# Hybrid mixer step, recurrence output: the eight value products of a job ahead of its eight state products

## Chip, cores and metric

The kernel runs as one program on the 8 cores of a Trainium2 chip, two dies of four cores. Each core works on its own part of the batch and none waits for another. The metric is device time in microseconds (us) of the slowest core. TensorE (PE in the rows) multiplies, VectorE (DVE), ScalarE (ACT) and GpSimd (POOL) do the rest, SyncE (SP) issues part of the DMAs.

## The reference, cut to what matters

One step of a two-layer backbone. Each layer normalises its input, feeds four token mixers from one projection, merges them with gates, projects, and ends in a SwiGLU FFN. The change lies in mixer B, a gated linear recurrence in chunks of 32 tokens, run forward and backward:

```python
scores = jnp.einsum("bhntk,bhntsk,bhnsk->bhnts", qc, decay, kc)
o_intra = jnp.einsum("bhnts,bhnsv->bhntv", scores, vc)
...
o_inter = jnp.einsum("bhntk,nbhkv->bhntv", qc * jnp.exp(bcum), s_starts)
o = (o_intra + o_inter).transpose(0, 2, 3, 1, 4).reshape(B, L, H, v.shape[-1])
```

`o_intra` is the part of the output that comes from the tokens nearby (scores times values), `o_inter` the part that comes from the running state. Four heads of 64 channels, 8192 latent and 8192 context tokens in all, 2048 tokens per core.

## The kernel before

A core keeps its 2048 tokens in four groups of 512 (`g`). The program of each engine is written out by hand, one list of calls per layer (`pe_first`, `pe_second` for TensorE), and every engine runs its list in order; semaphores (`S[...]`) couple them. A wait stands in the queue ahead of the instruction that needs it, so it holds all that is behind it on that engine.

Mixer B is cut into 16 jobs per layer: two pairs of heads (`p`), two directions (`dr`), four groups (`g`). A job's tensors are double buffered by `J % 2`. On TensorE a job consists of

- `pe_F`, `pe_Q` (through `pe_z`, L788): the projections, eight matmuls of 128x512 each;
- `pe_SC` (L938): the scores, 32 small matmuls; VectorE masks them into `PT` (L3058);
- `pe_TR` (L891): four transposes of the keys, which ScalarE copies to `khT` (L1935);
- `pe_KV` (L917): eight matmuls `khT` by `v_tm`, 128 rows by 64 columns of weights, 64 columns streamed; from them VectorE makes the states (`ring`, L2910) and ScalarE their bf16 copy `Sb` (L1947, L1948);
- `pe_out` (L943 to L964): the output, this change's place.

`pe_out` works in PSUM bank 6, 512 columns for the job's 512 tokens, partitions 0 to 63 for the first head of the pair and 64 to 127 for the second (`hh`). The bank is cut into four tiles of 128 tokens. For every tile it issues two value products (weights `v_tm`, 128 rows by 64 columns, streaming 128 columns of `PT`) and then two state products (weights `Sb`, 64 rows by 64 columns, streaming 128 columns of `qt`), which add to the same columns. A value product has start=True, so it overwrites its place; the state product behind it has start=False and adds. All waits of a job stand ahead of its first matmul: both halves of `PT`, `Sb`, `qt`, and that bank 6 has been read for the job before. `out` is signalled by the last matmul.

Who waits for `out`: ScalarE (`act_oacc`, L2011) or, in the second direction of a pair, VectorE (`dve_oadd`, L3026) takes bank 6 into `o_acc`; GpSimd (`pool_qt`, L4354) and VectorE (`dve_pt`) need it before they write the buffers `qt` and `PT` of the job after next.

Around mixer B the lists hold the other mixers: A (convolution as small matmuls, L999, its statistics L1010, and a store and reload through DRAM by SyncE, L4822), C and D, and modulation vectors (L829). Behind them come the gates (L1094, L1108), the output projection (L1783) and the FFN (L788, L1825), where nothing changes.

Of the kernel before, what the change touches and what calls it, by code (L numbers as in the profile page):

```python
# [213 lines left out]
def second(J):  # L214
    return J % 8 >= 4
# [684 lines left out]
def tile_of(J, i):  # L900

    return i if JOBS[J][1] == 0 else 3 - i
# [40 lines left out]
def pe_out(K, l, J):  # L943
    pe, S = K.pe, K.S
    p, dr, g = JOBS[J]
    pe.wait_ge(S["pt"], (l, J, 0))
    pe.wait_ge(S["pt"], (l, J, 1))
    pe.wait_ge(S["sb"], (l, J))
    pe.wait_ge(S["qt"], (l, J))
    if J:  # L950
        pe.wait_ge(S["oadd" if second(J - 1) else "oacc"], (l, J - 1))
    elif l:
        pe.wait_ge(S["ln"], ((l, "m"), 3))
    for n in range(4):
        tile = tile_of(J, n)
        tsl = slice(tile * 128, tile * 128 + 128)
        for hh in range(2):
            hp = slice(64 * hh, 64 * hh + 64)
            pe.e.matmul(K.ps[6][hp, tsl], lhsT=K.v_tm[:, g * 4 + tile, p * 128 + 64 * hh:p * 128 + 64 * hh + 64], rhs=K.PT[J % 2][:, hh, tile, :],  # L959
                        start=True, stop=False)  # L960
        for hh in range(2):
            hp = slice(64 * hh, 64 * hh + 64)
            i = pe.e.matmul(K.ps[6][hp, tsl], lhsT=K.Sb[J % 2][hp, n, :], rhs=K.qt[J % 2][hp, tsl], start=False, stop=True)  # L963
    i.then_inc(*S["out"].up((l, J)))  # L964


# [145 lines left out]
def pe_first(K, l):  # L1112
# [23 lines left out]
    pe_SC(K, 0, 1)  # L1136
    pe_TR(K, 0, 1)
    pe_out(K, 0, 0)
    pe_KV(K, 0, 1)
    pe_AG(K, 0, 0)  # L1140
    pe_AV(K, 0, 0)
    pe_out(K, 0, 1)
    pe_F(K, 0, 3)
    pe_TR(K, 0, 2)
# [27 lines left out]
    pe_KV(K, 0, 3)  # L1172
    pe_F(K, 0, 7)
    pe_out(K, 0, 2)
    pe_mod(K, 0, 5)
    pe_SC(K, 0, 3)
# [3888 lines left out]
```

## Time and profile before

| | us |
|---|---|
| median of 3 runs | 2308.26 |
| range | 2305.96 to 2598.2 |
| the profiled execution | 2308.42 |
| its span, slowest core | 2307.3 |
| its spans over all cores | 2290.1 to 2307.3 |

The rows below are of core 3, the slowest. Times of the trace start with the span. The mixers of the first layer lie from about 60 to 386 us, those of the second from about 1195 to 1480 us. Matmuls are pipelined: the time given with one is from its start to its modelled end, so the distance between two starts says what one costs in a row of several.

### The profile page before, as it was taken

The page shows a single profiled execution, that of the slowest core. Times are in us where ns is not written, and L with a number is a line of the kernel's source. Part 1 is how long each engine was busy: PE and PEld are TensorE (multiplying, and loading weights), DVE is VectorE, ACT ScalarE, POOL GpSimd, SP SyncE. Part 2 cuts the span into 40 slices and gives each one's busy share as a digit, 9 for nine tenths or more (in the row PEclk, how much of TensorE's full clock was granted, in tenths as well). Part 3 has the DMA queues.
Part 4 walks back from the last instruction along what each step waited for, and adds up shares of the span by engine and source line. Part 5 has one row for each costly group of instructions (what it writes and reads, how often), then busy time and mean ns, then how long its engine had stood idle before and what let it go on. Part 6 is the DMA issues. An engine that isn't in the chain of part 4 may idle for free.

```text
span 2307.3 us, 37672 instructions; the slowest of 8 cores (2290.1 to 2307.3 us)
## 1 busy us (share of the span) xinstructions
PE 2135.8 (93%) x13360; PEld 1018.2 (44%) x13360; DVE 1107.6 (48%) x1618; ACT 815.8 (35%) x1246; POOL 479.4 (21%) x653
## 2 busy tenths in 40 slices
PE   1698789999998999999999998999999899999997
PEld 0355444444443444444444554444444344444443
DVE  1545577993345222212255667799434622221226
ACT  2787664222224110011148877422222411001111
POOL 1323220004434000000143433000443400000011
PEclk8799889999999999999999998999999999999999
DMA  9355452123221442222253846212322122212213
GB/s 213 89 128 94 85 133 49 33 37 110 38 92 28 78 75 35 36 38 44 62 165 75 154 82 139 50 33 37 110 37 92 19 46 44 35 32 42 44 26 146
DMA packets 57159, 167.49 MB, mean 73 GB/s; under 512 B 14608, under 2 KB 33808, under 8 KB 47504
## 3 DMA queue, kind: packets, MB, share of 16 engines
q0 software_dynamic: 18544, 95.82, 24.2%
q1 hardware_dynamic: 38432, 69.26, 9.5%
q8 instruction: 111, 1.82, 0.3%
q14 instruction: 72, 0.59, 0.1%
HBM read 231.51 MB, written 29.36 MB: 113 GB/s over the span
## 4 chain that ended last, share of the span: by engine, by line
PE 83%; ACT 4%; DMA 4%; issue 4%; DVE 4%; POOL 1%; SPq 0%; DVEq 0%; ACTq 0%; POOLq 0%
PE ps L788 54%; PE ps L1825 13%; PE ps L1783 4%; PE ps L1108 4%; DMA wp<-wt 3%; PE ps L999 2%; PE ps L669 1%; DVE ntmp L767 1%; PE ps L959 1%; PE ps L963 1%; ACT h L690 1%; PE ps L876 1%; PE ps L829 1%; PE ps L1094 1%; SPq L4822 0%
## 5 line engine op out<-in xcount | busy, mean ns | idle before, releaser
L788 PE MATMUL ps<-h,wp 128*128 128x512 bf16 x6272 | 1440.2, 384 | 47.7 <-DVE act L4302 11.1
L788 PEld LDWEIGHTS ps<-h,wp 128*128 128x128 bf16 x6272 | 612.4, 99 | 794.6 <-issue 90.3
L4302 DVE TENSOR_TENSOR act<-ps,sil 128x512 bf16<-128x512 f32 x176 | 121.4, 692 | 484.3 <-PE ps L788 475.0
L2869 ACT ACTIVATE sil<-ps 128x512 f32<-128x512 f32 x176 | 104.6, 597 | 644.5 <-PE ps L788 644.5
L1825 PE MATMUL ps<-act,wp 128*128 128x512 bf16 x1408 | 305.5, 379 | 4.1 <-DVE act L4302 4.1
L577 POOL DMA_DIRECT2D wp<-wt x120 | 65.6, 547 | 1156.2 <-PE ps L788 910.2
L2078 ACT ACTIVATE sg<-ps 128x512 f32<-128x512 f32 x256 | 152.8, 597 | 380.8 <-PE ps L788 357.1
L4253 DVE SCALAR_TENSOR_TENSOR x<-ps,mod,x 128x512 f32<-128x512 f32 x192 | 144.2, 751 | 241.7 <-PE ps L1825 194.4
L1825 PEld LDWEIGHTS ps<-act,wp 128*128 128x128 bf16 x1408 | 137.5, 98 | 171.1 <-issue 5.9
L3207 DVE TENSOR_TENSOR pr<-ps,sg 128x512 f32<-128x512 f32 x128 | 88.0, 688 | 93.3 <-ACT sg L2078 48.4
L1783 PE MATMUL ps<-merged,wp 128*128 128x512 bf16 x512 | 111.8, 379 | 3.1 <-DVE pr L3209 3.1
L3241 POOL TENSOR_TENSOR mt<-mt,pr 128x512 f32<-128x512 f32 x64 | 81.0, 1266 | 121.4 <-DVE pr L3207 121.4
L639 POOL TENSOR_TENSOR sq<-x 128x512 bf16<-128x512 f32 x64 | 75.6, 1195 | 141.1 <-DVE x L4253 91.1
L767 DVE TENSOR_TENSOR ntmp<-x,rstd 128x512 f32<-128x512 f32 x128 | 95.6, 778 | 15.9 <-ACT rstd L703 9.4
L1783 PEld LDWEIGHTS ps<-merged,wp 128*128 128x128 bf16 x512 | 50.0, 98 | 63.9 <-issue 4.0
L637 ACT ACTIVATE sq<-x 128x512 bf16<-128x512 f32 x68 | 39.3, 619 | 94.9 <-DVE x L4253 89.3
L3209 DVE SCALAR_TENSOR_TENSOR pr<-ps,cpk_sb,sg 128x512 f32<-128x512 f32 x64 | 47.9, 749 | 48.6 <-POOL mt L3241 42.5
L4368 POOL TENSOR_TENSOR keys<-em,T 128x384 bf16<-128x384 f32 (+2 forms) x96 | 67.3, 726 | 6.7 <-DVE em L3033 5.2
L829 PE MATMUL ps<-cs_bf,wp 128*128 128x1 bf16 x768 | 23.1, 164 | 37.8 <-DMA wp<-wt 35.5
L876 PE MATMUL ps<-wp,h 128*128 128x256 bf16 x256 | 32.7, 287 | 25.3 <-DMA wp<-wt 21.9
L3091 DVE TENSOR_TENSOR_SCAN lf_t<-mpk_sb,lf_t 128x512 f32<-128x512 f32 x32 | 42.2, 1325 | 19.3 <-ACT lf_t L2021 19.2
L999 PE MATMUL ps<-pu,wg 32*32 32x128 f32 x1536 | 50.0, 281 | 1.6 <-issue 1.6
(143 smaller groups left out, 1883.2 us busy)
## 6 DMA issues: line engine op xcount, KB each, us to landing
wp<-wt POOLq DMA_DIRECT2D x50, 1024.0 KB, 9.1
wp<-wt POOLq DMA_DIRECT2D x46, 512.0 KB, 5.4
x<-xT SPq DMA_DIRECT2D x8, 2048.0 KB, 17.0
wp<-wt POOLq DMA_DIRECT2D x16, 704.0 KB, 6.5
xs<-x SPq DMA_DIRECT2D x4, 2048.0 KB, 6.2
x<-xs SPq DMA_DIRECT2D x4, 2048.0 KB, 13.3
yT<-yb SPq DMA_DIRECT2D x32, 256.0 KB, 2.5
ub<-stg SPq DMA_DIRECT2D x4, 1536.0 KB, 9.7
```

The source lines that it names most:

```text
L767: dve.e.tensor_tensor(out=K.tmp[i % NTMP][:], in0=K.x[:, g, kc, :], in1=K.rstd[g % 2][:], op=ALU.mult).then_inc(*S["nt"].up((tag, g, kc)))
L788: i = K.pe.e.matmul(K.ps[bank][:], lhsT=wt[:, off + kc * step:off + kc * step + 128], rhs=K.h[:, kc, GS[g]], start=(kc == 0), stop=(kc == ...
L999: i = pe.e.matmul(out[rs], lhsT=K.wg[v % NWG][rs, 96 * q + 32 * d:96 * q + 32 * d + 32], rhs=apx(K.pu[rs, 1 - ch, gi, d:d + 1], [[6, 32], ...
L1108: i = pe.e.matmul(K.ps[yb][:], lhsT=w, rhs=outs[j][:, c, GS[g]], start=(c == 0), stop=(c == 1))
L1783: i = pe.e.matmul(K.ps[u % 4][:], lhsT=wt[:, o:o + 128], rhs=K.merged[:, m, GS[g]], start=(m == 0), stop=(m == KC - 1))
L1825: i = pe.e.matmul(K.ps[u % 4][:], lhsT=wt[:, o:o + 128], rhs=K.ffa[:, jj, GS[g]], start=(jj == 0), stop=(jj == 10))
L2078: act.e.activation(out=K.sg[n % 2][:], in_=K.ps[2 * (n % 3) + 1][:], func=AF.Sigmoid).then_inc(*S["sg"].up((l, m, g, j)))
L2869: act.e.activation(out=K.sil[u % 2][:], in_=K.ps[2 * (u % 2)][:], func=AF.Silu).then_inc(*S["fsil"].up((l, hf, jj, g)))
L3207: dve.e.tensor_tensor(out=dst, in0=yb[:], in1=K.sg[n % 2][:], op=ALU.mult).then_inc(*S["prod"].up(key))
L3241: gp.e.tensor_tensor(out=out, in0=acc, in1=pr, op=ALU.add).then_inc(*S["gadd"].up((l, m, g, j)))
L4253: dve.e.scalar_tensor_tensor(out=K.x[:, g, n, :], in0=K.ps[u % 4][:], scalar=K.mod[:, l, c0 + n:c0 + n + 1], in1=K.x[:, g, n, :], op0=ALU. ...
L4302: dve.e.tensor_tensor(out=K.ffa[:, jj, GS[g]], in0=K.ps[2 * (u % 2) + 1][:], in1=K.sil[u % 2][:], op=ALU.mult).then_inc(*S["fact"].up((l, ...
```

## The change

In `pe_out` the loop over four tiles with two value products and two state products each becomes two loops: first all eight value products, tiles 0 to 3, then all eight state products in the order of the job's direction as before. Of the value products only those of tile 0 have start=True, one for each half; the others have start=False. Of the state products only the last tile's have stop=True. Operands, sizes, waits and the signal are the same.

```diff
+    for tile in range(4):
+        tsl = slice(tile * 128, tile * 128 + 128)
+        for hh in range(2):
+            hp = slice(64 * hh, 64 * hh + 64)
+            pe.e.matmul(K.ps[6][hp, tsl], lhsT=K.v_tm[:, g * 4 + tile, p * 128 + 64 * hh:p * 128 + 64 * hh + 64], rhs=K.PT[J % 2][:, hh, tile, :],
+                        start=(tile == 0), stop=False)
     for n in range(4):
         tile = tile_of(J, n)
         tsl = slice(tile * 128, tile * 128 + 128)
         for hh in range(2):
             hp = slice(64 * hh, 64 * hh + 64)
-            pe.e.matmul(K.ps[6][hp, tsl], lhsT=K.v_tm[:, g * 4 + tile, p * 128 + 64 * hh:p * 128 + 64 * hh + 64], rhs=K.PT[J % 2][:, hh, tile, :],
-                        start=True, stop=False)
-        for hh in range(2):
-            hp = slice(64 * hh, 64 * hh + 64)
-            i = pe.e.matmul(K.ps[6][hp, tsl], lhsT=K.Sb[J % 2][hp, n, :], rhs=K.qt[J % 2][hp, tsl], start=False, stop=True)
+            i = pe.e.matmul(K.ps[6][hp, tsl], lhsT=K.Sb[J % 2][hp, n, :], rhs=K.qt[J % 2][hp, tsl], start=False, stop=(n == 3))
     i.then_inc(*S["out"].up((l, J)))
```

On TensorE, the first job of the first layer (the numbers behind names are those of the buffers; 64x128 is what one matmul writes), before:

```order
L938 MATMUL ps<-qp_113,keys_117 128x32 x32
L891 MATMUL pst<-cbf_sb,keys_117 128x128 x4
L959 MATMUL ps<-PT_120,v_tm 64x128 x2
L963 MATMUL ps<-qt_114,Sb_128 64x128 x2
L959 MATMUL ps<-PT_120,v_tm 64x128 x2
L963 MATMUL ps<-qt_114,Sb_128 64x128 x2
L959 MATMUL ps<-PT_120,v_tm 64x128 x2
L963 MATMUL ps<-qt_114,Sb_128 64x128 x2
L959 MATMUL ps<-PT_120,v_tm 64x128 x2
L963 MATMUL ps<-qt_114,Sb_128 64x128 x2
L917 MATMUL ps<-v_tm,khT_119 64x64 x8
L788 MATMUL ps<-h,wp_74 128x512 x16
```

and after the change, the same place:

```order
L938 MATMUL ps<-qp_113,keys_117 128x32 x32
L891 MATMUL pst<-cbf_sb,keys_117 128x128 x4
L958 MATMUL ps<-PT_120,v_tm 64x128 x8
L965 MATMUL ps<-qt_114,Sb_128 64x128 x8
L917 MATMUL ps<-v_tm,khT_119 64x64 x8
L788 MATMUL ps<-h,wp_74 128x512 x16
```

The same 16 matmuls stand between the transposes and the next job's L917; eight alternations have become two runs of eight. A later place of the first layer, where the block stands directly behind L917, before:

```order
L917 MATMUL ps<-v_tm,khT_118 64x64 x8
L959 MATMUL ps<-PT_121,v_tm 64x128 x2
L963 MATMUL ps<-qt_115,Sb_129 64x128 x2
L959 MATMUL ps<-PT_121,v_tm 64x128 x2
L963 MATMUL ps<-qt_115,Sb_129 64x128 x2
L959 MATMUL ps<-PT_121,v_tm 64x128 x2
L963 MATMUL ps<-qt_115,Sb_129 64x128 x2
L959 MATMUL ps<-PT_121,v_tm 64x128 x2
L963 MATMUL ps<-qt_115,Sb_129 64x128 x2
L788 MATMUL ps<-h,wp_73 128x512 x8
L829 MATMUL ps<-cs_bf,wp_71 128x1 x32
```

and after:

```order
L917 MATMUL ps<-v_tm,khT_118 64x64 x8
L958 MATMUL ps<-PT_121,v_tm 64x128 x8
L965 MATMUL ps<-qt_115,Sb_129 64x128 x8
L788 MATMUL ps<-h,wp_73 128x512 x8
L829 MATMUL ps<-cs_bf,wp_71 128x1 x32
```

Nothing moves past anything outside the block; on the other engines only line numbers change.

## Rows read from the trace of the kernel before

**Rows 1.** The page: busy time of each engine, and the chain that ended last.
```profile
PE 2135.8 (93%) x13360; PEld 1018.2 (44%) x13360; DVE 1107.6 (48%) x1618; ACT 815.8 (35%) x1246; POOL 479.4 (21%) x653
...
PE 83%; ACT 4%; DMA 4%; issue 4%; DVE 4%; POOL 1%; SPq 0%; DVEq 0%; ACTq 0%; POOLq 0%
```

**Rows 2.** Busy time of each engine in stretches of the mixers, core 3.
```profile
core 3: us, PE busy (x) PEld busy (x) DVE busy (x) ACT busy (x) POOL busy (x), PEclk, DMA share, GB/s
...
100.00:270.00 170.00, 150.90 (x1984) 89.42 (x1982) 90.46 (x156) 128.76 (x191) 59.84 (x117) 0.91 0.50 99
...
1380.00:1400.00 20.00, 8.79 (x113) 5.02 (x112) 17.34 (x34) 12.69 (x23) 7.06 (x14) 0.59 0.79 165
```

**Rows 3.** Single lines: count, duration ns min/median/max, first and last start us.
```profile
L959 PE MATMUL ps<-PT,v_tm x256: 216/243/317, 109.9 to 1453.6; 128*64 128x128 bf16 x128
```
```profile
L917 PEld LDWEIGHTS ps<-v_tm,khT x256: 106/113/159, 105.0 to 1443.4; 128*64 128x64 bf16 x128
```

**Rows 4.** TensorE in order of time, a warm block: start us, us, what.
```profile
320.31 0.32 PE L917 MATMUL ps<-v_tm,khT 128*64 128x64 bf16 x8
320.46 0.23 PE L959 MATMUL ps<-PT,v_tm 128*64 128x128 bf16 x2
320.61 0.24 PE L963 MATMUL ps<-qt,Sb 64*64 64x128 bf16 x2
320.79 0.25 PE L959 MATMUL ps<-PT,v_tm 128*64 128x128 bf16 x2
...
321.66 0.24 PE L963 MATMUL ps<-qt,Sb 64*64 64x128 bf16 x2
321.84 3.63 PE L788 MATMUL ps<-h,wp 128*128 128x512 bf16 x16
325.30 0.39 PE L891 MATMUL pst<-cbf_sb,keys 128*128 128x128 bf16 x4
```

**Rows 5.** TensorE in order of time, L917 ahead of another shape.
```profile
165.40 0.32 PE L917 MATMUL ps<-v_tm,khT 128*64 128x64 bf16 x8
165.64 1.90 PE L788 MATMUL ps<-h,wp 128*128 128x512 bf16 x8
```

**Rows 6.** The weight loads of one L917 group, in order of time.
```profile
114.17 0.32 PEld L917 LDWEIGHTS ps<-v_tm,khT 128*64 128x64 bf16 x8 [2.95 <-issue]
```

**Rows 7.** TensorE in order of time, a block at the lower clock.
```profile
1391.27 0.42 PE L917 MATMUL ps<-v_tm,khT 128*64 128x64 bf16 x8 [7.96 <-DVE ring L2910]
...
1394.37 0.32 PE L959 MATMUL ps<-PT,v_tm 128*64 128x128 bf16 x2
1394.62 0.31 PE L963 MATMUL ps<-qt,Sb 64*64 64x128 bf16 x2
1394.86 0.32 PE L959 MATMUL ps<-PT,v_tm 128*64 128x128 bf16 x2
...
1395.36 3.60 PE L788 MATMUL ps<-h,wp 128*128 128x512 bf16 x8
```

**Rows 8.** Waits, first layer's mixers: us in total, times, longest us.
```profile
POOL qt L4354 <- PE ps L963: 33.1, 7, 9.6
...
DVE o_acc L3026 <- PE ps L963: 12.5, 7, 5.1
...
ACT o_acc L2011 <- PE ps L963: 10.4, 6, 3.8
```
```profile
PE ps L959 <- issue: 3.8, 3, 3.4
...
PE ps L788 <- issue: 2.1, 1, 2.1
PE ps L999 <- issue: 1.6, 1, 1.6
```

**Rows 9.** The chain in order of time: start us, us, what.
```profile
109.89 0.25 PE ps L959 x2
```
```profile
172.70 2.71 POOL keys L4368 x3
```
```profile
301.47 9.70 DMA tncm<-tb
```
```profile
1453.63 0.18 PE ps L959 x2
```

**Rows 10.** Spans and mean granted TensorE clock of two cores.
```profile
core 3: 2307.3 us, clock 0.967
core 4: 2290.1 us, clock 0.980
```

## Prediction

> **What bounds the kernel now.** I read the page's busy line and its chain first [rows 1]: TensorE is busy 2135.8 us of a 2307.3 us span, and 83% of the chain that ended last is TensorE. So time taken off TensorE counts wherever the chain runs through it. The diff touches only `pe_out`, 32 blocks of 16 matmuls (16 jobs, two layers), all between 109.9 and 1455 us [rows 3]. So I read the stretches of the mixers next [rows 2]. The other engines are not full there: from 100 to 270 us ScalarE is busy 128.76 of 170 us and VectorE 90.46, with TensorE at 150.90. Only from 1380 to 1400 us is VectorE the fullest, 17.34 of 20. The stages behind (gates, output projection, FFN) hold no instruction that changes.
>
> **What one block costs.** In the timeline of a warm block [rows 4] two matmuls of L959 start at 320.46, two of L963 at 320.61, then every pair starts 0.17 to 0.18 us after the one ahead, until L788 takes over at 321.84. The reader is to see two things. A pair (the two halves hh) lasts 0.25 us, where one matmul of L959 lasts 0.243 [rows 3]: the halves run side by side. And streaming accounts for only a third of the step: 16 matmuls of 512 columns take from 321.84 to 325.30, 0.216 us each, so 128 columns need 0.054 us. The other 0.12 us come with each change of the array shape, from 128\*64 to 64\*64 or back. L917 bears this out: it has the shape 128\*64 too, and its four pairs of 64 columns take 0.15 us to the first L959 [rows 4], but 0.24 us to L788, which has another shape [rows 5].
>
> **What the change does to it.** Now each block changes shape eight times (seven inside it, one at its end). After, it changes twice: from values to states, and out of the block. No instruction, weight load, wait or DMA is added or removed, and the block's waits stay on its first matmul. The flags (one start per half instead of four) change no count and nothing is queued behind them, so I cost them at nothing; a flag's price has no row of its own, but L788 chains with seven start=False matmuls in eight run at 0.216 us per 512 columns [rows 4].
> New block, warm: three steps of 0.054 between value pairs, 0.175 to the first state pair, again three of 0.054, and 0.175 to the next work: 6 x 0.054 + 2 x 0.175 = 0.67 us. Old: 8 x 0.175 = 1.40 us. Gain 0.73 us.
> The step between two pairs of one shape with 128 columns isn't in the trace, so it has bounds. Below: L917's 0.15 / 4 = 0.037 us, at 64 columns. Above: the halves one after the other, 2 x 0.054 = 0.108 us (block 1.00, gain 0.40); and at the very top the old step, 0.175, with no gain. The state pairs, 64\*64, have no row of one shape in succession either; they stream the same 128 columns and get the same value and bounds. I take 0.054, since L917's step shows that four pairs of one shape do follow one another without the 0.12 us.
> At the lower granted clock a step is 0.245 us (1394.37 to 1394.62 to 1394.86 [rows 7]). Columns there cost twice, 0.108, so the gain is 6 x (0.245 - 0.108) = 0.82 us. Five or six of the 32 blocks lie there.
> A rule speaks against this. The Trainium skill (TensorE: Matmul & The Clock Gate, Part 3, What overlaps and what doesn't) says that a weight load runs under a matmul in flight only where their row groups differ. Successive value pairs share all rows. By that rule each would add its load's 0.106 us, and a new block would come to 6 x 0.160 + 0.35 = 1.31 us, a gain of 0.09. The trace disagrees already: the eight loads of L917, same rows, 0.106 us each at least [rows 3], are through in 0.32 us together [rows 6].
>
> **From block to kernel.** If every block lay on the end-setting path the gain were some 26.5 x 0.73 + 5.5 x 0.82 = 24 us. I walked the chain in order of time through both mixer stretches: 25 of the 32 blocks are pieces of it, 11 in the first layer and 14 in the second (first and last in [rows 9]), some 4.5 of them at the lower clock: 20.5 x 0.73 + 4.5 x 0.82 = 18.7 us. The other seven are passed by paths such as the keys of GpSimd at 172.70 and the mixer A store and reload up to 311 us [rows 9]; their gain turns into a longer wait on TensorE. Two deductions follow.
> First, TensorE also sits idle for nothing that the profile can name: 3.8 us ahead of L959, 2.1 ahead of L788, 1.6 ahead of L999 in the first layer [rows 8]. The largest, 3.40 us, splits a block after its first matmul. These are the places where I take the instruction stream to be late; time gained just ahead of such a place is waited away. Three places, one block each: 2.2 us, leaving 16.5.
> Second, a chain shows only the longest path. Seven of 32 blocks have a longer one beside them already, and after 0.7 us off a block more will. The waits speak for most of it surviving: VectorE's o_acc waited 12.5 us for L963, ScalarE's 10.4 and GpSimd's qt 33.1 in the first layer's stretch [rows 8], so the consumers start earlier when the block ends earlier. I take 0.7 of 16.5, about that share of 25 in 32 with a little off: **11.5 us**. This factor is a choice, bounded by 0 and 1.
> The sum is made against the profiled execution, 2308.42 us for a span of 2307.3. The median of before is 2308.26, so no correction: 2308.3 - 11.5 = **2297 us**, 0.5% less. A measurement of this kernel tells about 2% (46 us) from no change, so even the whole 24 us would read as "same".
>
> **Rivals.**
> *The gain survives whole on the path.* 18.7 us or somewhat more, up to 24: 2284 to 2290. For it: most waits of the other engines in the stretch are on TensorE. Against it: ScalarE at 76% in the first stretch [rows 2].
> *The gain is absorbed.* Other paths are just behind the chain: at the 1380 to 1400 stretch TensorE is busy 8.79 of 20 us and waits for VectorE's serial work [rows 2], and the 9.70 us DMA at 301.47 is fixed [rows 9]. If each layer's serial work began no earlier, only the blocks behind it would count: three behind 311 us in the first layer and five from 1399.8 us on in the second, 8 x 0.73 x 0.7 = 4 us: 2304. Against it: both pieces of serial work begin with results of TensorE, so they move forward with it.
> *The step is not the shape change.* If the halves or the weight loads of one shape don't overlap at 128 columns, a block gains 0 to 0.40 us, on the path and after the factor (x 25 x 0.7) 0 to 7 us: 2301 to 2308. Against it stand L917's rows. The Trainium skill's rule on weight loads (TensorE: Matmul & The Clock Gate, Part 3) is one of these cases: 0.09 x 25 x 0.7 = 1.6 us, 2307, and a third of their chance.
> *Slower: the clock.* After its 7.96 us wait at 1383 to 1391 us TensorE ran the work up to L788 x8 at the lower of its two clocks (1.2, not 2.4 GHz), and L788 x8 took 3.60 us [rows 7] where it takes half of 3.63 when warm [rows 4], 1.8 us lost each time. Time taken off a block that isn't on the path lengthens a wait, and a busy 1.40 us becomes a busy 0.67. The mean granted clock differs from core to core already, 0.967 on core 3 and 0.980 on core 4, with 17.2 us between their spans [rows 10]. Seven new falls would cost 12.6 us and cancel my gain; from there on it is slower, and ten give 2297 + 18 = 2315. For it: seven blocks off the path, and a block holds half the busy time it held. Against it: a wait that is itself on the chain doesn't grow.
>
> **How the numbers follow.** 2297 (2292 to 2301) has a chance of 0.45; whole gain 0.17; absorbed 0.17; step not the shape change 0.09; slower than before through the clock 0.12. Outside 2285 to 2309 lie some 0.06 of the whole gain's cases and more below, and 0.12 above, under 0.2 together. Over 2% faster would need 46 us, twice the whole of what the blocks can give: 0.01. Over 2% slower would need 25 falls of the clock more than seven: 0.01.
>
> **What would show it.** In the changed kernel a block is L958 x8 and L965 x8. Right: warm, L965 starts 0.34 us after L958 (3 x 0.054 + 0.175) and the next work 0.34 us after that; 0.67 a block; matmuls within a phase in pairs 0.054 apart. TensorE's idle time in the mixer stretches grows by what is absorbed: about 12 us if 12 are saved. Wrong in the step: phases of 0.5 us or more. Wrong in the factor: blocks of 0.67 and a span that moved by under 5 or over 17 us. The clock rival shows as mean granted clocks under 0.965 on most cores. The unnamed idle time before L958, L788 and L1001 shows whether the late instruction stream took more than the 2.2 us.

## Result, and the profile after

| | before | after |
|---|---|---|
| median, 20 runs each | 2307.75 us | 2303.82 us |
| ratio of the comparison | | 0.9954 (0.9938 to 0.9970) |
| spans of the profiled execution | 2290.1 to 2307.3 us | 2281.0 to 2292.5 us |

The ratio leaves out disturbed runs, in which one die or both ran longer at a lower clock whatever the kernel; the medians of all runs hold them, so the ratio is the figure to go by. 0.46% of 2307.75 is 10.6 us (7 to 14), where 11.5 had been forecast. Two later comparisons of the same kernel gave 0.9947 (0.9932 to 0.9962) and 0.9950 (0.9919 to 0.9981), 12.2 and 11.5 us. All rows of after are of core 7, its slowest, unless they say otherwise.

TensorE in order of time, the places that answer to the warm block of [rows 4]:

```profile
311.80 0.32 PE L917 MATMUL ps<-v_tm,khT 128*64 128x64 bf16 x8
311.95 0.39 PE L958 MATMUL ps<-PT,v_tm 128*64 128x128 bf16 x8
312.27 0.41 PE L965 MATMUL ps<-qt,Sb 64*64 64x128 bf16 x8
312.62 3.63 PE L788 MATMUL ps<-h,wp 128*128 128x512 bf16 x16
...
327.04 0.41 PE L958 MATMUL ps<-PT,v_tm 128*64 128x128 bf16 x8
327.38 0.41 PE L965 MATMUL ps<-qt,Sb 64*64 64x128 bf16 x8
327.72 0.32 PE L917 MATMUL ps<-v_tm,khT 128*64 128x64 bf16 x8
```

Values to states is 0.34 us, states to the next work 0.34, a block 0.68 us instead of 1.40. The block at 311.95 comes out at 0.67: it follows L917, which has its shape. The weight loads of the second block, by themselves:

```profile
327.04 0.25 PEld L958 LDWEIGHTS ps<-PT,v_tm 128*64 128x64 bf16 x8 [0.42 <-issue]
327.38 0.25 PEld L965 LDWEIGHTS ps<-qt,Sb 64*64 64x64 bf16 x8
```

Eight loads, of 0.106 us and more each, are through in 0.25 us, under the matmuls. The rows also show what differs at a change of shape: the first loads of L965 start at 327.38, with their own matmuls and 0.09 us after the last load of L958 has ended. Within L958 a load runs ahead of its matmul: in the single records the loads of the second pair start at 327.065 and its matmuls at 327.118, 0.05 us later. At the lower clock the reader finds the same picture, stretched (1.13 us, [rows 7] had 1.96):

```profile
281.69 0.64 PE L958 MATMUL ps<-PT,v_tm 128*64 128x128 bf16 x8 [0.38 <-ACT Sb L1950]
282.25 0.63 PE L965 MATMUL ps<-qt,Sb 64*64 64x128 bf16 x8
282.82 1.04 PE L788 MATMUL ps<-h,wp 128*128 128x512 bf16 x2
```

The page's busy line and engines of the chain, against [rows 1]:

```profile
PE 2110.0 (92%) x13360; PEld 1007.2 (44%) x13360; DVE 1104.8 (48%) x1618; ACT 816.0 (36%) x1246; POOL 480.0 (21%) x653
...
PE 80%; ACT 5%; DVE 4%; DMA 4%; issue 4%; SPq 1%; POOL 0%; DVEq 0%; ACTq 0%; POOLq 0%
```

Between the slowest cores of the two executions, TensorE's busy time fell by 25.8 us and the span by 14.8. TensorE's share of the chain fell from 83 to 80%: part of what it gave up now lies with others. The chain in order of time shows where (first and last of the blocks on it):

```profile
118.00 0.34 PE ps L958 x8
...
1437.81 0.34 PE ps L958 x8
```

Counted as before, 16 of the 32 blocks are pieces of it now, eight in each layer, where 25 were. Core 1 shows the same step, from 23 to 16. The waits on the block's end, first layer, against [rows 8]:

```profile
POOL qt L4356 <- PE ps L965: 23.1, 5, 12.7
...
DVE o_acc L3028 <- PE ps L965: 6.3, 3, 4.4
...
ACT o_acc L2013 <- PE ps L965: 4.7, 3, 3.7
```

All three totals are shorter, and so are their means over the eight cores (30.8 to 20.2, 9.8 to 5.2 and 8.5 to 4.5 us): the consumers now more often find the block finished.

### The profile page after: what moved, and what is told of

Same layout as the page of the kernel before. It is cut to its first block, busy times and chain, and to the rows that moved or that the text cites. A ratio compares the mean times of both kernels' runs of the same rounds, so it can differ in the third digit from the quotient of the medians.

```text
span 2292.5 us, 37672 instructions; the slowest of 8 cores (2281.0 to 2292.5 us)
## 1 busy us (share of the span) xinstructions
PE 2110.0 (92%) x13360; PEld 1007.2 (44%) x13360; DVE 1104.8 (48%) x1618; ACT 816.0 (36%) x1246; POOL 480.0 (21%) x653
## 4 chain that ended last, share of the span: by engine, by line
PE 80%; ACT 5%; DVE 4%; DMA 4%; issue 4%; SPq 1%; POOL 0%; DVEq 0%; ACTq 0%; POOLq 0%
PE ps L788 53%; PE ps L1827 13%; PE ps L1785 4%; PE ps L1110 4%; DMA wp<-wt 3%; PE ps L1001 2%; SPq L4824 1%; DMA tncm<-tb 1%; DVE ntmp L767 1%; PE ps L669 1%; ACT h L690 1%; PE ps L1096 1%; DMA ub<-stg 1%; PE ps L829 1%; PE ps L876 0%
```

## Experiments

The theory: each change of the array's shape costs TensorE 0.12 us, pairs of one shape follow each other at streaming speed, and the kernel gets back the part of it that lies on the path. The rivals: the flags; a state product that has to wait for the value product just written to the same columns; TensorE's clock.

**Flags alone.** The order of before, with the flags of the change.

```diff
-                        start=True, stop=False)
+                        start=(n == 0), stop=False)
...
-            i = pe.e.matmul(K.ps[6][hp, tsl], lhsT=K.Sb[J % 2][hp, n, :], rhs=K.qt[J % 2][hp, tsl], start=False, stop=True)
+            i = pe.e.matmul(K.ps[6][hp, tsl], lhsT=K.Sb[J % 2][hp, n, :], rhs=K.qt[J % 2][hp, tsl], start=False, stop=(n == 3))
```

> The order of before (value pair, state pair, four times) with the flags of the change: start=True only on the first tile's value pair, stop only on the last state pair. Theory (each change of the array's shape costs 0.12 us): nothing changes, a warm block stays at 1.40 us (steps of 0.17 to 0.18), the kernel at the time of before within its noise. Rival (clearing the bank's flags costs time): three starts per half fewer, the block shortens, and the kernel takes part or all of the 0.5%.

Ratio 0.9999 (0.9989 to 1.0010). TensorE in order of time:

```profile
321.91 0.25 PE L959 MATMUL ps<-PT,v_tm 128*64 128x128 bf16 x2
322.09 0.24 PE L963 MATMUL ps<-qt,Sb 64*64 64x128 bf16 x2
322.26 0.25 PE L959 MATMUL ps<-PT,v_tm 128*64 128x128 bf16 x2
```

The steps are those of before, with a start or without. The flags cost nothing that shows, neither in the steps nor beyond 0.1% in time; the effect is the order's.

**Half the shape changes.** Two tiles' values, their states, and again.

```diff
+    for n0 in (0, 2):
+        for n in (n0, n0 + 1):
...
+                pe.e.matmul(K.ps[6][hp, tsl], lhsT=K.v_tm[:, g * 4 + tile, p * 128 + 64 * hh:p * 128 + 64 * hh + 64], rhs=K.PT[J % 2][:, hh, tile, :],
+                            start=(n == 0), stop=False)
+        for n in (n0, n0 + 1):
...
+                i = pe.e.matmul(K.ps[6][hp, tsl], lhsT=K.Sb[J % 2][hp, n, :], rhs=K.qt[J % 2][hp, tsl], start=False, stop=(n == 3))
```

> Two tiles' value pairs, then their state pairs, twice: four shape changes per block instead of eight (before) or two (the change). Theory: block 4 x 0.175 + 4 x 0.054 = 0.92 us warm, a gain of 0.48 per block, two thirds of the change's 0.72; the kernel gains two thirds of 0.46%, 0.3%, about 7 us. Rival (the cost is a state product's wait for the value product just written to the same columns; the other step is something else): here too no state pair follows at once on its own value pair, so that rival gives the full gain of the change for these steps: all steps of one phase to the next short.

```profile
331.73 0.30 PE L960 MATMUL ps<-PT,v_tm 128*64 128x128 bf16 x4
331.96 0.30 PE L967 MATMUL ps<-qt,Sb 64*64 64x128 bf16 x4
332.19 0.30 PE L960 MATMUL ps<-PT,v_tm 128*64 128x128 bf16 x4
332.43 0.30 PE L967 MATMUL ps<-qt,Sb 64*64 64x128 bf16 x4
332.65 0.32 PE L917 MATMUL ps<-v_tm,khT 128*64 128x64 bf16 x8
```

This block takes 0.92 us, the median block 0.926, where 0.92 was expected, so the time goes by the number of shape changes. The kernel: 0.9956 (0.9942 to 0.9969), 10 us (7 to 13) where about 7 were expected; this comparison can't tell it from the whole change (0.9947).

**One shape, alternating order.** Each state product reads all 128 rows, so that the state part of the output is the sum over both heads.

```diff
-            i = pe.e.matmul(K.ps[6][hp, tsl], lhsT=K.Sb[J % 2][hp, n, :], rhs=K.qt[J % 2][hp, tsl], start=False, stop=True)
+            i = pe.e.matmul(K.ps[6][hp, tsl], lhsT=K.Sb[J % 2][:, n, :], rhs=K.qt[J % 2][:, tsl], start=False, stop=True)
```

> The order of before, alternating pair by pair, with before's flags, but each state product takes all 128 rows of Sb and qt instead of its 64: the same shape as a value product, 128*64. It sums both heads' states, so the state part of the output is another one; counts and columns are the same. Theory: no shape change is left inside the block, so steps are 0.054 to 0.06 us although the order alternates and each state pair adds to the columns just written: block 7 x 0.054 + 0.175 = 0.55 us, under the change's 0.68, and the kernel gains 0.5 to 0.6%. Rival (the order on the same columns costs): steps into the state pairs stay near 0.175 and the block near 1 us or more.

```profile
327.85 0.25 PE L959 MATMUL ps<-PT,v_tm 128*64 128x128 bf16 x2
327.93 0.22 PE L963 MATMUL ps<-qt,Sb 128*64 128x128 bf16 x2
327.99 0.22 PE L959 MATMUL ps<-PT,v_tm 128*64 128x128 bf16 x2
328.05 0.22 PE L963 MATMUL ps<-qt,Sb 128*64 128x128 bf16 x2
328.10 0.22 PE L959 MATMUL ps<-PT,v_tm 128*64 128x128 bf16 x2
```

This settles the cause. The order is that of before, each state pair adds to the columns that the value pair ahead has just written, and still the steps are 0.055 us behind the first of 0.08. Only the shape of the state products, weights and matmul alike, differs from before, where the steps were 0.175. The median block is 0.57 us, 0.47 where L917 with the same shape follows. Ratio 0.9933 (0.9916 to 0.9949), 15.4 us, a little over the 0.5 to 0.6% expected.

**The change beside them.** Same chip, as yardstick.

> The change itself on the same chip as the three others: block 0.68 us warm, kernel 0.3 to 0.6% under before. It is the yardstick for them.

0.9947 (0.9932 to 0.9962), block 0.688 us.

**One layer at a time.** The change for `l == 0` alone, and for `l == 1` alone; the other layer keeps the old loop.

```diff
+    if l == 0:
+        for tile in range(4):
...
+    else:
+        for n in range(4):
```

> The change in the first layer's 16 blocks only. By the count of blocks on the chain (11 against 14) the first layer should hold 0.44 of the gain: 4.6 of 10.5 us, 0.2%. The two profiled executions say otherwise: from the first block to the first gate product the first layer lost 10 us, the second layer 5. If that is no accident of one execution, this run gains 0.3% and the next 0.15%.

> The change in the second layer's 16 blocks only. By the count of blocks on the chain it holds 0.56 of the gain: 5.9 us, 0.26%; by the two profiled executions a third, 3.5 us, 0.15%. Together with the run of the first layer it should add up to the whole, 0.46%.

0.9965 (0.9934 to 0.9995) and 0.9967 (0.9947 to 0.9987): 8.1 and 7.6 us. Both layers give, by about the same; the intervals are as wide as the split that they were to tell, and the two add up to 15.7 us, more than the 10.6 to 12.2 of the whole but within those intervals. That the first layer gives twice the second, as the two profiled executions had it, is not borne out.

**A block as long as before, without the shape changes.** The value products issued four times.

```diff
-    for tile in range(4):
+    for k in range(16):
+        tile = k % 4
...
-                        start=(tile == 0), stop=False)
+                        start=(k == 0), stop=False)
```

> The order of the change, with the eight value products issued four times over (added four times, so the output's value part is four times too large): no shape change more, but 12 pairs of 0.054 us more, 0.65 us. A block is as long as before, 1.33 us warm, and busy throughout. Theory (the kernel gains by the block's length on the path): the gain is gone, the time within 0.1% of before. Rival (the gain is in what a busier or less busy TensorE does to its granted clock): the time differs clearly from before, faster if streaming keeps the clock up.

```profile
322.62 1.06 PE L959 MATMUL ps<-PT,v_tm 128*64 128x128 bf16 x32
323.61 0.41 PE L966 MATMUL ps<-qt,Sb 64*64 64x128 bf16 x8
323.96 3.63 PE L788 MATMUL ps<-h,wp 128*128 128x512 bf16 x16
```

1.34 us here, median 1.36, and the gain is gone: 1.0017 (0.9998 to 1.0036). The mean granted clocks are 0.970 to 0.981. Streaming instead of changing shape bought nothing, so the gain is in the block's length and not in what it does to the clock. If anything it is slower than before, 0.17% where at most 0.1% was expected; it also has 1536 more instructions for TensorE to fetch (768 matmuls and their weight loads), and TensorE's unnamed waits in the first layer's mixers (100 to 386 us) are 8.1 us on average over the cores, against 5.7 before. Whether that is the reason wasn't tried.

**Waits split.** The waits for `Sb` and `qt` moved behind the eight value products.

```diff
-    pe.wait_ge(S["sb"], (l, J))
-    pe.wait_ge(S["qt"], (l, J))
...
+    pe.wait_ge(S["sb"], (l, J))
+    pe.wait_ge(S["qt"], (l, J))
     for n in range(4):
```

> The change, and the waits for Sb and qt moved behind the eight value products, which need neither. In the profile after, TensorE waits 5.7 us in five places ahead of the values for Sb; each can hide up to 0.34 us of value work: 1 to 1.7 us better than the change if all of it counts, 0.05%, too little to tell by time; the profile should show the waits for Sb ahead of the state products, shorter by up to 0.34 us each. Rival: nothing, the values wait for PT or bank 6 at the same places.

TensorE's wait for `Sb`, over the whole span (us, times, longest), with the change:

```profile
PE ps L958 <- ACT Sb L1950: 5.7, 5, 2.9
```

and with the waits split:

```profile
PE ps L965 <- ACT Sb L1950: 1.2, 1, 1.2
```

The wait has moved to the state products and shrunk, from 3.6 to 7.4 us on the cores of two other executions of the change to 1.2 to 3.9 us on those of this one. In time it doesn't show: 0.9948 (0.9922 to 0.9974). The value products read neither `Sb` nor `qt`, so the result is the same, and no cost shows, so it is the version I would keep; that it beats the change isn't shown.

**A reload out of the way of the instruction stream.** In mixer A's reload:

```diff
     sp.wait_ge(S["au"], (l, 3 if ch else 7))
+    if l == 0 and ch == 0:
+        sp.wait_ge(S["out"], (l, 4))
     for c in range(8):
```

> The change, and in the first layer mixer A's second reload (eight DMAs of pu<-ub, 192 KB each, issued at 177 to 184 us) waits until the output block of job 4 is done, at about 185 us; it is first read at 234 us. Theory (TensorE's unnamed wait of 2.6 to 5.0 us that splits this block is its instruction stream, late behind the transfers in the DMA engines): with the reload gone from that time the wait there shrinks to under 1.5 us and the kernel gains 0 to 3 us over the change, less if the wait moves to the next block of instructions. Rival (the wait has another cause, or the 1 MB weight load ahead of the reload causes it): the wait stays at 2.6 us or more.

> The change again, on the chip of the run beside it, as its yardstick: block 0.68 us, the unnamed wait in the block of job 4 at 2.6 to 5.0 us, the kernel 0.3 to 0.6% under before.

TensorE around the block of job 4 with the late reload (core 0, the slowest):

```profile
182.20 0.22 PE L958 MATMUL ps<-PT,v_tm 128*64 128x128 bf16 x1
187.16 0.58 PE L958 MATMUL ps<-PT,v_tm 128*64 128x128 bf16 x7 [4.74 <-issue]
```

and in the change beside it (core 4, the slowest):

```profile
182.70 0.22 PE L958 MATMUL ps<-PT,v_tm 128*64 128x128 bf16 x1 [1.59 <-ACT Sb L1950]
184.94 0.38 PE L958 MATMUL ps<-PT,v_tm 128*64 128x128 bf16 x7 [2.02 <-issue]
```

The reload is not what makes the wait: without it the wait is 2.2 to 5.2 us over the eight cores, as with it (2.0 to 5.5). The ratios are 0.9956 (0.9930 to 0.9983) and 0.9950 (0.9919 to 0.9981). The DMA view of core 0 from 178 to 184 us shows what was left in the engines:

```profile
q0 software_dynamic: 116, 0.88, 92.4%
q1 hardware_dynamic: 90, 0.02, 2.3%
```

Almost nothing but the weight load, on q0, and it fills them. Whether that load delays the instructions wasn't tried.

## Why the prediction held, and where it missed

**The step and the block.** Right, to a few hundredths: 0.67 us was forecast, 0.687 is the median of all blocks. Behind it two terms are off and cancel, as the starts of the single matmuls in the trace of after show: within a phase the first step is 0.080 us and the next two 0.056, and a change of shape after a run of one shape is 0.152, not 0.175; 0.080 + 2 x 0.056 + 0.152 = 0.344, where 3 x 0.054 + 0.175 = 0.337. So the 0.175 of the alternating order holds both, the late first step and the change: 0.152 + (0.080 - 0.056) = 0.176. That the two errors cancel is luck.

**Weight loads.** Loads of the same rows ran under matmuls in flight, and the block is at 0.68 us. The Trainium skill (TensorE: Matmul & The Clock Gate, Part 3, What overlaps and what doesn't) says that a weight load runs under a matmul in flight only where their row groups differ. By that rule the prediction had estimated 1.31 us; for this pattern the measurement decides against it.

**Flags at nothing.** Shown by the run with flags alone.

**From block to kernel.** 11.5 us against 10.6 (7 to 14): right in size. The two deductions behind it had less to stand on than the block. The 2.2 us for the instruction stream came out too large: TensorE's unnamed waits in the first layer's mixers, 5.7 us before on average over the cores, are 6.3, 7.2 and 6.8 in the three profiled executions of the change, 0.6 to 1.5 more. The factor of 0.7 was a choice, and that the sum landed within 1 us is in part luck. It stood for paths just behind the chain, and the chain after shows them: of 25 blocks on it 16 are left. By the mean of the two counts, 20.5 of 32, the 24 us would come to 15, still more than measured; a chain counts a piece as a whole even where the next path is 0.1 us behind.

The runs give the share directly. Against their own comparisons 15.3 us off the blocks (32 x 0.477) gave 10.1, 22.8 us (32 x 0.714) gave 10.6, 12.2 and 11.5 in the three comparisons of the change, and 26.6 us (32 x 0.832) gave 15.4: 0.46 to 0.66 of what leaves the blocks reaches the end, and with the intervals of the times 0.3 to 0.9. Where 24 us off the blocks were forecast to give 11.5, the share was 0.48. The rest is TensorE's longer wait, on average over the six fully recorded cores 4.2 us more between the first block and the gates in the first layer and 5.6 in the second, 9.8 together where about 12 were forecast.

**The split over the layers.** The step "11 in the first layer and 14 in the second" was read off one core's chain. The chain does differ between cores (12 and 11 on core 1), and the two runs gave 8.1 and 7.6 us. For the sum it made no difference; as a forecast of where the gain arises it was no better than one half each.

**The instruction stream.** That TensorE's unnamed waits are late instructions was an assumption. The traces bear it out twice. First, by place: counted in TensorE's recorded instructions (matmuls, loads, semaphores), the larger unnamed waits of the first layer stand ahead of numbers 1723, 1979, 2235, 2491, 4027, 4283, 4539, 4795 or 5307 on the cores that are fully recorded, all with the same remainder by 256. Number 2235 lies in the block of job 4, behind its first matmul, in before and after alike. Second, by time: the profile has the transfers of instructions, and those on queue q8 are all of 16384 bytes, 111 of them for TensorE's 28368 recorded instructions, about one per 256, and 117 where TensorE has 1536 (6 x 256) more. The page of before and of after:

```profile
q8 instruction: 111, 1.82, 0.3%
```

Before, one such transfer runs from 184.29 to 185.44 us and TensorE goes on at 186.75; after, from 181.63 to 182.71 and TensorE goes on at 184.17; with the late reload, from 184.74 to 185.76 and TensorE goes on at 187.16. In all 110 unnamed waits of over 1.4 us that the fully recorded cores of all runs have in the first layer, the last transfer of q8 ends 0.7 to 1.9 us before TensorE goes on, in 107 of them inside the wait. The longest of these waits is 5.7 us (the run with four times the values, core 4). What makes it late stays open: the reload that I named is not it. In these three traces it starts when the weight load on q0 has run for 7 us or more; that points at the weight load and doesn't show it.

**Clock.** The clock rival didn't come: the mean granted clocks after are 0.971 to 0.981, before 0.967 to 0.980:

```profile
core 0: 2286.7 us, clock 0.971
...
core 3: 2282.4 us, clock 0.980
core 4: 2281.0 us, clock 0.973
core 5: 2289.6 us, clock 0.977
core 6: 2283.0 us, clock 0.981
core 7: 2292.5 us, clock 0.977
```

## What to carry to other kernels

Where small matmuls of two shapes alternate on TensorE, count the changes of shape and not the columns: here each cost 0.12 us, more than twice the 0.054 us that the pair between two changes streams, and sorting the work by shape halved the block with the same instructions. The groups that accumulate into the one bank were sorted here with start=True on the first matmul of each half of the partitions alone; the sorted order with the old flags wasn't tried. Then multiply by the share that reaches the end: even on an engine that is busy 93% of the span and holds 83% of the chain, only about half did (0.46 to 0.66), and a chain read off before the change overstates it, since it shows no path that is just behind.

## What the runs showed of the hardware that I had not expected

The first step of a run of one shape is longer than the next (0.080 against 0.056 us), and leaving a run costs less (0.152) than leaving a single pair (0.175). At a change of shape the first weight loads start only with their own matmuls (327.38 us for both), where within a run of one shape they start 0.05 us ahead. An accumulation into columns written by the pair right ahead costs nothing that shows: 0.055 us from one to the next, the same as from pair to pair within the value products (0.056). And a late block of instructions stops TensorE for up to 5.7 us at fixed places in its instruction stream, 256 apart or a multiple of it. The wait is listed under "issue" alone; the transfer of 16384 bytes on q8 that ends shortly before TensorE goes on tells what it was.
